# The second half of a sequence's pages is queued ahead of the next sequence's cached keys

## The diff under test

In the loop over the sequences, the load of the window keys of sequence b + 1 moves from ahead of the weight slice and the second half of sequence b's pages to behind them. The waits of each load are the same, and so is every transfer.

```diff
                 for b in range(2, DB):
                     load_values(l, b)
-                    if b + 1 < DB:
-                        load_keys(l, b + 1)
                     load_side(l, b - 1)
                     load_pages(l, b, numbers, 1)
                     if b + 1 < DB:
+                        load_keys(l, b + 1)
                         numbers = page_numbers(b + 1)
                         load_pages(l, b + 1, numbers, 0)
```

## The program it belongs to

```python
for l in range(DEPTH):                                    # DEPTH = 2
    k_past = cache_sb_k[l][page_table].reshape(db, past_len, C_HEADS, HEAD_DIM)   # db = 8, past_len = 2048: 16 pages of 128
    v_past = cache_sb_v[l][page_table].reshape(db, past_len, C_HEADS, HEAD_DIM)
    cache = (cache_win_k[l], cache_win_v[l], k_past, v_past, state_gla[l], state_ssm[l], state_conv[l])
    xs, st_s = block(xs, c_sample, pos_s, p, cache)

def block(x, c, pos, p, cache):
    ...
    mixed, new_state = token_mixing(h, pos, p, cache)     # A: dilated window attention, C: stick-breaking over the pages
    x = x + gate1 * mixed
    ...
    x = x + gate2 * hier_moe(...)                         # 32 experts of 1024 x 512
```

## Where the time went without the edit

| | |
|---|---|
| time, median of 3 runs | 1678.35 us (1677.44 to 1683.11) |
| the profiled execution's own time | 1682.37 us |
| its span | 1680.6 us |
| TensorE matmul busy | 1577.4 us (94%) |
| VectorE, ScalarE busy | 504.7 us (30%), 352.0 us (21%) |
| DMA moved | 611.53 MB, mean 364 GB/s |
| chain that ended last, by engine | PE 75%, DMA 11%, DVE 6%, SPq 3% |
| pages, in that chain | DMA ring<-in_pool_kv 3%, SPq L546 3% |

### Profiler output for the unedited kernel

The page is one execution under the profiler, slowest core; times in us unless marked ns, Lnnn a source line. Parts: engine busy times, 40 slices in busy tenths (PEclk is TensorE's granted clock), DMA queues, the critical chain, the costliest instruction groups (busy, mean ns, idle before and its releaser), DMA issues.

```text
span 1680.6 us, 24103 instructions
## 1 busy us (share of the span) xinstructions
PE 1577.4 (94%) x9946; PEld 776.7 (46%) x9946; DVE 504.7 (30%) x1213; ACT 352.0 (21%) x709; POOL 33.6 (2%) x54
## 2 busy tenths in 40 slices
PE   5999898999999999999899998989999999999986
PEld 3676554564333333333257665556433333333322
DVE  2353666650001001010144537765300100100113
ACT  2121254331110111011032114533310111011101
POOL 2000100010000000000000000001000000000000
PEclk9999999899999999999999999999999999999999
DMA  9984699998999999999997658996699999999993
GB/s 389 417 330 153 231 344 377 340 398 335 419 420 419 420 419 420 419 420 420 420 382 284 241 182 289 384 376 264 284 420 420 420 420 420 419 420 420 420 420 160
DMA packets 116263, 611.53 MB, mean 364 GB/s; under 512 B 13362, under 2 KB 15539, under 8 KB 53299
## 3 DMA queue, kind: packets, MB, share of 16 engines
q1 hardware_dynamic: 113442, 597.87, 88.9%
q0 software_dynamic: 2704, 12.03, 1.8%
HBM read 604.04 MB, written 5.81 MB: 363 GB/s over the span
## 4 chain that ended last, share of the span: by engine, by line
PE 75%; DMA 11%; DVE 6%; SPq 3%; ACT 2%; issue 1%; DVEq 0%; POOL 0%; ACTq 0%
PE PS L1258 35%; PE PS L751 10%; DMA big<-in_w_gate 3%; PE PS L1190 3%; DMA ring<-in_w_down 3%; DMA ring<-in_pool_kv 3%; PE PS L1182 3%; PE PS L653 3%; SPq L546 3%; PE PS L1198 3%; PE PS L698 2%; PE PS L1118 2%; PE PS L1222 2%; DVE big L1760 2%; DMA ring<-in_w_ada 2%
## 5 line engine op out<-in xcount | busy, mean ns | idle before, releaser
L1258 PE MATMUL PS<-ring,big 128*64 128x512 f32 x2304 | 510.7, 595 | 16.3 <-DMA ring<-in_w_down 6.9
L1258 PEld LDWEIGHTS PS<-ring,big 128*64 128x64 f32 x2304 | 162.5, 137 | 334.4 <-issue 333.9
L1405 ACT ACTIVATE big<-PS 128x1024 f32<-128x1024 f32 (+5 forms) x226 | 133.2, 612 | 751.5 <-PE PS L1258 325.8
L751 PE MATMUL PS<-mT,ring 128*128 128x320 f32 x768 | 218.2, 436 | 0.0
L1258 PE MATMUL PS<-cst,big 128*64 128x512 f32 x384 | 170.2, 594 | 6.0 <-DMA big<-in_w_gate 3.2
L1760 DVE TENSOR_TENSOR big<-big,PS 128x512 f32<-128x512 f32 (+4 forms) x60 | 38.0, 633 | 456.1 <-PE PS L1258 355.3
L1258 PE MATMUL PS<-big 128*64 128x512 f32 x384 | 170.1, 595 | 0.0
L751 PEld LDWEIGHTS PS<-mT,ring 128*128 128x128 f32 x768 | 142.8, 191 | 57.3 <-issue 2.4
L1258 PEld LDWEIGHTS PS<-cst,big 128*64 128x64 f32 x384 | 50.6, 136 | 74.1 <-issue 70.5
L2306 DVE COPY big<-PS 128x512 f32<-128x512 f32 x16 | 11.1, 692 | 211.7 <-PE PS L1198 211.7
L698 PE MATMUL PS<-ring,cT 128*32 128x128 f32 x1536 | 52.5, 295 | 18.6 <-DMA ring<-in_w_ada 15.9
(11 more groups left out here) (309 smaller groups left out, 1394.4 us busy)
## 6 DMA issues: line engine op xcount, KB each, us to landing
ring<-in_w_up SPq DMA_DIRECT2D x128, 1024.0 KB, 22.3
ring<-in_w_down SPq DMA_DIRECT2D x92, 1024.0 KB, 26.1
ring<-in_pool_kv SPq DMA_DIRECT2D x256, 256.0 KB, 7.4
ring<-in_w_gate SPq DMA_DIRECT2D x64, 1024.0 KB, 22.9
ring<-in_w_ada SPq DMA_DIRECT2D x48, 1024.0 KB, 14.6
cst<-in_w_gate SPq DMA_DIRECT2D x32, 1024.0 KB, 19.8
big<-in_w_gate SPq DMA_DIRECT2D x32, 1024.0 KB, 22.0
ring<-in_w_in SPq DMA_DIRECT2D x24, 1024.0 KB, 5.3
```

What stands on the lines that cost most here:

```text
L751: i = mm(PS[:, c % 2, 0:T], in_block(j)[:, k, m * 128:(m + 1) * 128], mT[:, k, :], start=(k == 0), stop=(k == 7))
L1258: i = mm(PS[SLOTS * x:SLOTS * x + SLOTS, out_bank + half, :], stationary(k, x), w, start=(k == 0), stop=(k == steps - 1))
L1405: return nc.scalar.activation(out, in_, ACT.Copy)
```

## On the chip

Change in run time: +0.47%.

| | before | after |
|---|---|---|
| median of 14 runs each | 1678.32 us (1676.01 to 1683.11) | 1685.29 us (1682.18 to 1692.02) |
| ratio after to before, 95% interval | | 1.0047 (1.0035 to 1.0059) |
| the profiled execution's own time, span | 1682.37 us, 1680.6 us | 1685.18 us, 1683.4 us |
| chain that ended last, SPq | 3% | 7% |

The kernel is slower by 0.47%, about 7 us. Both profiled executions of the kernel before that this study has (1682.37 and 1683.85 us) are above its median, so the two traces alone differ by less than the medians, 2.8 us. The traces are used for where things happen, the timed runs for how much they cost.

A forecast was written before the change was run, and what follows sets the result against it. The prediction took the later steps as bound by bytes at 371 GB/s; about 2 us less in the first layer and 0 to 1 in the second took 1678.35 less 2.4 to 1676 us, 8 times in 10 between 1670.5 and 1681.5.

The forecast's parts named there:

- the later steps are bound by bytes: Later steps of the sequence loop: transfers set the pace, DMA engines full at 371 GB/s; the change removes no bytes.
- pages land earlier in the later turns: Second half of the pages: 1.31 MB of keys no longer precede them, so they land up to 3.5 us earlier.
- The waits to be had: TensorE waits that could shrink: 3.29 and 2.13 us in the first layer, 1.49 us before sequence 6 in the second.
- the earlier pages are worth 2 us in the first layer: First layer: pages of later steps land about 1.5 us earlier, sequence 7's slack covers their delay; about 2 us less.
- the first turn costs 2 us of backlog: Loop's first turn: the gap before the pages carries nothing; up to 3.5 us come back as backlog, estimated 2 us.
- the second layer has about 2 us of slack before sequence 7: Second layer: sequence 7's pages land near 1136 us, about 2 us ahead of use; gain there about nil.
- the experts behind keep their length: Experts after the sequence loop: same length, they only start earlier.
- The way to the other side: First turn's gap costs its full 3.5 us in both layers, sequence 7's pages late, lower clock follows: about 1683 us.

## Review

### Why the prediction was wrong

The prediction said 1676 us; it is 1685.3 us, outside the range and on the other side. The main cause of the measured outcome is the idle DMA queue of the loop's first turn, once in each layer. SyncE issues in order. With the keys behind the pages, it stands at the wait for the slots of the pages with nothing queued behind the weight slice, and 1.31 MB of keys that could go out do not: 83 instead of 348 GB/s from 212 to 216 us. Moving the keys in that turn alone made the kernel slower by 0.36% (0.23 to 0.48), 6 us; moving them in all other turns made 0.03% (-0.12 to 0.18). Both of these kernels ran at the same mean granted clock, 0.9874 and 0.9873, so the clock is not what sets them apart.

The Trainium skill, page "DMA: Bandwidth & Descriptors", section "Anatomy of one DMA — SWDGE (gpsimd) path", says that "DMA engines do not wait on semaphores": the wait stands on the issuing sequencer, and the engines only consume what is queued. The trace agrees: SyncE waits from about 208.8 to 213.7 us, and the DMA share falls to 0.32 in the stretch from 212 to 216 us.

Below, a step is the work on one sequence, from step 0 to step 7; it begins with the scores of the sequence's pages. Dummy matmuls are matmuls whose result nobody reads, put where TensorE would wait. Point by point:

- That the later steps are bound by bytes and that the change removes none was borne out. With TensorE kept busy in its waits by dummy matmuls, and the clock at 1.00 in these steps, neither order gained time: 0.9994 (0.9980 to 1.0007) in the old order, 1.0018 (1.0005 to 1.0030) with the later turns moved.
- That pages land earlier in the later turns was right: the waits before sequences 4 and 5 of the first layer fell from 1.15 and 3.29 us to none and 0.27 us where only the later turns were moved.
- The waits to be had were read incompletely. The prediction counted one of 1.49 us in the second layer, before sequence 6. The trace of the kernel before has a longer one before sequence 5:

```profile
1104.31 3.53 PE L966 MATMUL PS<-ring,big 128*32 128x512 f32 x16 [3.22 <-DMA ring<-in_pool_kv]
```

- That the earlier pages are worth 2 us in the first layer, since the pages of sequence 7 have slack there, was the step that failed first. No keys of a next sequence ever preceded the pages of sequence 7, and they release the last step; steps 4 to 6 mostly reach that wait sooner. In the first layer of the kernel before, these pages landed at 316.5 us and were used at 321.22 us. But step 6 had run at a low clock there (19.9 us instead of 15.3), and that made 4.6 us of the 4.7 us of slack. With dummy matmuls in the old order, so at full clock, TensorE waits for these pages, 0.17 and 1.00 us. A late step of low clock is no slack to count on. With the later turns alone moved, the timed runs show no gain.
- That the first turn costs 2 us of backlog in each layer was right in kind and too small. The first pair of profiles gives 0.82 MB or 2.2 us, but step 0 took 16.4 us in the one and 14.9 us in the other, which hides a part. In the old order with dummy matmuls ahead of sequences 4 to 6, all later than these rows, step 0 took 14.9 us too. That kernel took in 4.01 MB from 208 to 220 us, the kernel after the change 2.38 MB. The rows of the old order are these (length, busy us of the engines, granted clock, DMA share, GB/s):

```profile
208.00:212.00 4.00, 2.96 (x43) 2.03 (x43) 3.46 (x9) 1.40 (x4) 0.00 (x0) 1.00 1.03 369
212.00:216.00 4.00, 3.85 (x47) 1.96 (x51) 3.03 (x10) 1.98 (x5) 0.00 (x0) 1.00 0.86 343
216.00:220.00 4.00, 4.00 (x49) 2.59 (x39) 1.81 (x4) 2.02 (x7) 0.00 (x0) 1.00 0.85 291
```

  Step 0 begins 1.5 us earlier in the kernel after. Counted over 30 us from the start of a step 0 of 14.9 us, 10.4 to 10.7 MB came in with the keys ahead (three layers) and 9.3 to 9.4 MB with the keys behind (three layers). That is 1.3 MB less, all of the keys, 3.4 us at 371 GB/s. The last page of a layer lands later by less than that. As the mean of the profiles of this study it lands 113.2 us after the first turn's values are issued where the first turn is moved (three kernels, two layers), and 111.1 us where it is not (five kernels), 2.1 us a layer; for a step 0 of 14.9 us alone it is 2.6 us. The timed 6 us are 3 us a layer.
- That the second layer has about 2 us of slack before sequence 7 was wrong. The slack was 0.2 us at most (landing at 1137.8, use at 1138.00 us). It was worked out from when the engines run dry and the bytes of w_out, where the landing itself can be read from the trace.
- That the experts behind keep their length was wrong by 1 to 2 us in the second layer. From the start of the output projection to the end of the kernel it takes 524.6 to 525.3 us in the four profiles with the later turns in the old order, and 526.3 to 526.5 us in the four with them moved. The rows of the kernel before and then of the kernel after, from 30 us after that start, show a granted clock that falls, while TensorE is busy throughout:

```profile
1185.85:1195.85 10.00, 10.00 (x62) 7.36 (x61) 8.40 (x38) 3.38 (x6) 0.00 (x0) 1.00 1.01 418
1195.85:1205.85 10.00, 8.54 (x27) 4.26 (x25) 0.85 (x2) 3.62 (x5) 0.00 (x0) 1.00 0.18 72
```

```profile
1186.93:1196.93 10.00, 10.00 (x61) 7.26 (x60) 8.39 (x38) 3.38 (x6) 0.00 (x0) 0.94 1.01 419
1196.93:1206.93 10.00, 10.00 (x28) 4.87 (x26) 0.42 (x1) 2.22 (x3) 0.00 (x0) 0.89 0.18 72
```

- The way to the other side that the prediction names, the first turn's gap at its full price with sequence 7 too late in both layers, is close to what happened. The prediction gave 1683 us for it, and 0.15 to all of the slower side.

What stays open: 2.1 us a layer are 4.2 us of some 7. The rest may be the lower clock, behind the new waits before sequence 7 and in the second layer's experts. In the profile after, the last step of the first layer began 4.1 us earlier than in the profile before and took 22.5 instead of 17.9 us. Dummy matmuls in the waits before sequences 5 and 7 brought the full change from 0.47% to 0.30% over the kernel before, but the intervals overlap. Why the clock of the experts falls with the later turns moved is not known. It may be why their earlier pages gained nothing: with only these turns moved, the last page landed 99.2 to 100.3 us after the end of step 0, and 100.1 to 101.5 us after it in the old order.

### What to carry to other kernels

In a queue that one engine issues in order, a load whose wait is over belongs ahead of a load whose wait is not, above all in the first turn of a loop, when nothing is queued yet that would cover the wait; where the stretch is bound by bytes, most of what the transfers lose there comes back at the last load. A wait taken out of the middle of such a stretch need not gain anything: read the landing and the first use of its last load, at full clock, not only the waits in the middle. When two traces are compared over a gap, compare ones in which the step before it took equally long. And compare medians before sizing an effect of 0.3% from two traces.

### What the runs showed of the hardware

The granted clock fell behind short waits of TensorE: to 0.50 behind 3.17 us and 3.04 us, and to 0.57 in the mean of 10 us behind 1.99 us. It did not fall behind 1.93, 1.64 or 1.49 us, nor behind 2.21 us in the full change with dummy matmuls, but it fell to 0.66 in the mean of 5 us behind 1.55 us in the second profile of the kernel before: the same wait is not punished every time. The rows show two levels, 1.00 and 0.50 where a stretch is not mixed, which the Trainium skill, page "TensorE: Matmul & The Clock Gate", Part 1, gives as 2.4 and 1.2 GHz. Step 0 took 14.9, 16.4, 17.7 or 19.0 us in different profiles with no wait for a transfer in it and the same wait of 2.71 us for VectorE; it was longer where the granted clock behind that wait was lower, 1.00 in some profiles and 0.50 in others. And a mean clock raised by dummy matmuls did not mean less time: 0.9924 instead of 0.9907 with dummy matmuls in the kernel before, at a ratio of 0.9994. Between executions of one kernel it is otherwise: over the 52 timed runs of the kernel before that have a clock on record, a mean clock lower by 0.001 goes with about 1.2 us more.
